# Gated attention levels: decay carried in place, one head's queries on GpSimd

**Profiler page.** The page is one execution under the profiler, slowest core; times in us unless marked ns, Lnnn a source line. Parts: engine busy times, 40 slices in busy tenths (PEclk is TensorE's granted clock), DMA queues, the critical chain, the costliest instruction groups (busy, mean ns, idle before and its releaser), DMA issues. The chain is left out here.

```text
span 1181.8 us, 16641 instructions; the slowest of 8 cores (1168.6 to 1181.8 us)
## 1 busy us (share of the span) xinstructions
PE 1032.4 (87%) x6470; PEld 850.0 (72%) x6470; DVE 652.1 (55%) x1222; ACT 444.4 (38%) x936; POOL 197.8 (17%) x226
## 2 busy tenths in 40 slices
PE   3799988887998798898999999986999568989997
PEld 1577888886897787795467788885466536989953
DVE  1463578694244789622694765556588873233311
ACT  3333342635263334422573232322477435022210
POOL 3000063641001647200202222100000000001100
PEclk9789999898999799899999999997999778978899
DMA  9902000012020000304503100452102154769900
GB/s 256 315 6 72 1 1 1 1 53 93 1 72 1 1 1 1 114 30 113 186 1 93 55 19 19 144 150 100 68 5 72 72 171 150 254 189 296 333 20 18
DMA packets 71661, 104.78 MB, mean 89 GB/s; under 512 B 11682, under 2 KB 38082, under 8 KB 71582
## 3 DMA queue, kind: packets, MB, share of 16 engines
q1 hardware_dynamic: 63998, 102.28, 26.9%
q10 hardware_dynamic: 7520, 1.42, 0.8%
q0 software_dynamic: 64, 0.02, 0.0%
HBM read 103.07 MB, written 0.64 MB: 88 GB/s over the span
## 5 line engine op out<-in xcount | busy, mean ns | idle before, releaser
L252 PE MATMUL banks<-chunk_hi,h_hi_at 128*128 128x256 f32 (+1 forms) x384 | 118.6, 309 | 6.7 <-DVE chunk_lo L351 2.5
L253 PE MATMUL banks<-chunk_lo,h_hi_at 128*128 128x256 f32 (+1 forms) x384 | 116.5, 303 | 0.0
L254 PE MATMUL banks<-chunk_hi,h_lo 128*128 128x256 f32 (+1 forms) x384 | 116.4, 303 | 0.0
L252 PE MATMUL banks<-h_hi_at,chunk_hi 128*128 128x512 f32 x224 | 94.8, 423 | 13.7 <-DVE h_lo L740 7.6
L2873 PE MATMUL banks<-ffn_inT,weights_at 128*128 128x130 f32 x704 | 91.3, 301 | 4.5 <-PEq L2736 4.5
L2873 PEld LDWEIGHTS banks<-ffn_inT,weights_at 128*128 128x128 f32 x704 | 91.1, 216 | 4.7 <-issue 4.7
L253 PE MATMUL banks<-h_lo,chunk_hi 128*128 128x512 f32 x224 | 91.7, 409 | 0.0
L254 PE MATMUL banks<-h_hi_at,chunk_lo 128*128 128x512 f32 x224 | 91.5, 409 | 0.0
L252 PEld LDWEIGHTS banks<-chunk_hi,h_hi_at 128*128 128x128 f32 x384 | 74.7, 195 | 11.9 <-issue 3.0
L253 PEld LDWEIGHTS banks<-chunk_lo,h_hi_at 128*128 128x128 f32 x384 | 74.5, 194 | 2.7 <-issue 0.2
L254 PEld LDWEIGHTS banks<-chunk_hi,h_lo 128*128 128x128 f32 x384 | 74.4, 194 | 2.5
(11 more groups left out here) (509 smaller groups left out, 2246.5 us busy)
## 6 DMA issues: line engine op xcount, KB each, us to landing
weights_at<-in_w_in SPq DMA_DIRECT2D x13, 2048.0 KB, 9.8
weights_at<-in_w_up SPq DMA_DIRECT2D x22, 1024.0 KB, 14.1
ada_weights<-in_w_ada SPq DMA_DIRECT2D x4, 2048.0 KB, 22.4
weights_at<-in_w_out SPq DMA_DIRECT2D x4, 2048.0 KB, 18.6
weights_at<-in_w_down SPq DMA_DIRECT2D x4, 2048.0 KB, 15.9
x_tile<-in_x SPq DMA_DIRECT2D x8, 512.0 KB, 16.0
ada_gate_weights<-in_w_ada SPq DMA_DIRECT2D x2, 2048.0 KB, 15.6
x_ring<-in_x SPq DMA_DIRECT2D x8, 512.0 KB, 3.5
```

What stands on the lines that cost most here:

```text
L252: nc.tensor.matmul(out, a_hi, b_hi, start=start, stop=False)
L253: nc.tensor.matmul(out, a_hi, b_lo, start=False, stop=False)
L254: return nc.tensor.matmul(out, a_lo, b_hi, start=False, stop=stop)
```

**Timings so far.**

| what | value |
|---|---|
| median of 3 runs | 1182.89 us (1182.11 to 1194.75) |
| the profiled execution | 1183.59 us; span of its slowest core 1181.8 us |
| busy: TensorE / VectorE / ScalarE / GpSimd | 1032.4 / 652.1 / 444.4 / 197.8 us |
| gla attention, both groups (152 to 282 us) | TensorE busy 107.3 us, granted clock 1.00 then 0.87 |
| hgrn attention, both groups (377 to 500 us) | TensorE busy 103.2 us, granted clock 0.86 then 0.91 |
| score products of two levels with one gap job between and no wait, start to start | 4.55 us (hgrn, 401.34 to 405.89 us) |
| one VectorE multiply of keys, 128x512 | 0.68 to 1.99 us |

**Computes.**

```python
b_cum = jnp.cumsum(g_c, axis=2)
diff = b_cum[:, :, :, None, :] - b_cum[:, :, None, :, :]
decay = jnp.exp(jnp.where(causal, diff, -jnp.inf))
scores = jnp.einsum('bhtd,bhsd,bhtsd->bhts', q_c, k_c, decay)
o_c = (jnp.einsum('bhts,bhsv->bhtv', scores, v_c)
       + jnp.einsum('bhtd,bhdv->bhtv', q_c * jnp.exp(b_cum), state))
b_last = b_cum[:, :, -1:, :]
state = (jnp.exp(b_last[:, :, 0, :, None]) * state
         + jnp.einsum('bhsd,bhsv->bhdv', k_c * jnp.exp(b_last - b_cum), v_c))
```

**Modification.** The levels run in the order 0 to 6. At level 0 each query is multiplied by the decay of its own step, and the keys are as they are. From then on keys and queries are carried in place: going to level l, the left halves of the blocks of level l-1 among the keys, and their right halves among the queries, are multiplied by one decay for each block of 2^(l-1) tokens. These block decays need few columns (1,008 for all levels together), so that a group has one exponential of 1,024 step decays and one of the block decays, where it had seven of 1,024 columns. There is one copy of keys and of queries: carrying to a level waits for the score products of the level ahead. VectorE carries keys and the queries of the first head, GpSimd the queries of the second. The two top levels, now last, are still copied by ScalarE. The diagonal products are written 64 columns wide. ScalarE's work at the end of the first group is put in another order.

```diff
+            def carry(g, l):
+
+                if l > 1:
+                    pool.wait_ge(block_decay, g + 1)
+                    pool.wait_ge(level_q2, 6 * g + l - 1)
+                pool.wait_ge(score, 2 * (7 * g + l))
+                queries, decay = carried_queries(1, l)
+                pool.tensor_tensor(queries, queries, decay, ALU.mult).then_inc(level_q2, 1)
...
-            pool.memset(Q[:, :, :, :], 0.0).then_inc(blank, 1)
-            pool.wait_ge(blank, 1)
+            for hh in range(2):
+                pool.memset(Q[64 - 64 * hh:128 - 64 * hh, hh, :], 0.0).then_inc(blank, 1)
+            pool.wait_ge(blank, 2)
             for g in range(2):
...
+                pool.wait_ge(step_decay, g + 1)
+                pool.tensor_tensor(Q[64:128, 1, :], D[64:128, 0:T], m.qT[64:128, g, :], ALU.mult).then_inc(first_q, 1)
...
             def start(g):
 
...
                 if g:
                     act.wait_ge(rec, NT)
                 nc.scalar.activation(dec, m.bT[:, g, :].rearrange("p (i t) -> p i t", t=P)[:, :, P - 1], ACT.Exp).then_inc(eb, 1)
-                exponential(7 * g)
-                exponential(7 * g + 1)
-
+                act.wait_ge(diff, DIFFS * (g + 1))
+                blocks = D[:, T:2 * T - (2 * T >> 6)]
+                nc.scalar.activation(blocks, blocks, ACT.Exp).then_inc(block_decay, 1)
+
+            steps(0)
             start(0)
...
-                act.wait_ge(diag, g + 1)
+                if g:
+                    act.wait_ge(o_mm, 4)
                 nc.scalar.activation(qe[:, :], m.bT[:, g, :], ACT.Exp).then_inc(eb, 1)
-                for j in range(2, 7):
-                    exponential(7 * g + j)
-                    if j < 4:
-                        keep_top(g, j - 2)
-                    if j >= 3:
-                        gap.store_act(act, g, j - 2)
-                if g:
+                for st in range(1, 5):
+                    gap.store_act(act, g, st)
+                if g == 0:
+                    steps(1)
+                else:
                     take_root(norm_parts[0][0])
-                gap.store_act(act, g, 7)
+                gap.store_act(act, g, 5)
+                keep_top(g, 5)
+                gap.store_act(act, g, 6)
+                keep_top(g, 6)
                 if g == 0:
                     start(1)
+                gap.store_act(act, g, 7)
...
                     for i in range(NT):
                         out = bank(base(s) + i // 4).rearrange("p (h i t) -> p h i t", h=2, i=4)[:, :, i % 4, :]
-                        ins = nc.tensor.matmul(out, C[:, l % 2, i * P:(i + 1) * P], Q[:, l % 2, :, i * 64:(i + 1) * 64],
-                                               start=True, stop=True)
+                        ends = Q[:, :, i * P:(i + 1) * P].rearrange("p h (n two t) -> p h n two t", two=2, t=1 << (st - 1))[:, :, :, 1, :]
+                        ins = nc.tensor.matmul(out, m.kT[:, g, i * P:(i + 1) * P], ends, start=True, stop=True)
...
-                def differences(j):
...
+                def differences():
+
+                    if g:
+                        dve.wait_ge(level_q, 6)
+                        dve.wait_ge(level_q2, 6)
+                    for l in range(1, 6):
+                        n = P >> l
+                        ends = b3.rearrange("p i (n t) -> p i n t", n=n)[:, :, :, (1 << l) - 1]
+                        out = block_decays(l).rearrange("p (i n) -> p i n", n=n)
+                        V.tensor_tensor(out[:, :, 1:n], ends[:, :, 1:n], ends[:, :, 0:n - 1], ALU.subtract).then_inc(diff, 1)
+                        V.tensor_copy(out[:, :, 0:1], ends[:, :, 0:1]).then_inc(diff, 1)
...
+                def carry(l):
+
+                    s, n = 1 << (l - 1), T >> l
+                    keys = m.kT[:, g, :].rearrange("p (n two t) -> p n two t", two=2, t=s)[:, :, 0, :]
+                    queries, before = carried_queries(0, l)
+                    decay = block_decays(l - 1).rearrange("p (n two) -> p n two", two=2)
+                    dve.wait_ge(score, 2 * (7 * g + l))
...
+                    V.tensor_tensor(keys, keys, decay[:, :, 1].unsqueeze(2).to_broadcast([P, n, s]), ALU.mult).then_inc(level_k, 1)
+                    V.tensor_tensor(queries, queries, before, ALU.mult).then_inc(level_q, 1)
...
+                if g == 0:
...
+                    first_queries()
                 dve.wait_ge(eb, 3 * g + 1)
                 V.tensor_tensor(ke[:, :], ke[:, :], m.kT[:, g, :], ALU.mult).then_inc(kd, 1)
-                differences(1)
-                if g == 0:
-                    V.memset(C[:, :, :], 0.0).then_inc(blank_keys, 1)
-                dve.wait_ge(blank_keys, 1)
-                keys(0)
-                differences(2)
+                differences()
+                if g:
+                    first_queries()
                 diagonal()
...
+                for l in range(1, 7):
+                    carry(l)
+                    if l < 6:
+                        pick(l - 1)
+                    if l in (1, 2, 3):
+                        states((range(0, 2), range(2, 5), range(5, NT - 1))[l - 1])
```

More of the change, by code:

```diff
@@ L945, in stage_gated_attention @@
     p = k.place
-    E = p(f"{nm}_decay", [P, 2, T], 160)
-    C = p(f"{nm}_level_keys", [P, 2, T], 168)
+    D = p(f"{nm}_block_decay", [P, 2 * T], 160)
+    qk = p(f"{nm}_qk", [P, T], 168)
     S = p(f"{nm}_scores", [P, 2, NT, P], 176)
@@ L954, in stage_gated_attention @@
     junk = p(f"{nm}_square_scratch", [P, 2, P], 220)
-    Q = p(f"{nm}_level_queries", [P, 2, 2, T // 2], 96)
-    own = k.small[:, 248:250]
+    Q = p(f"{nm}_level_queries", [P, 2, T], 96)
+    own = p(f"{nm}_head_rows", [P, 64], 7)
     dec, warmed = k.small[:, 80:88], k.small[:, 79:80]
@@ L960, in stage_gated_attention @@
     sname = lambda n: k.sem(f"{nm}_{n}")
-    diff, expd, level_k, level_q = sname("diff"), sname("exp"), sname("level_keys"), sname("level_queries")
+    diff, step_decay, block_decay = sname("block_diff"), sname("step_decay"), sname("block_decay")
+    first_q, level_k, level_q, level_q2 = sname("first_queries"), sname("level_keys"), sname("level_queries"), sname("level_queries_2")
     score, picked, prod, diag = sname("score"), sname("picked"), sname("qk"), sname("diagonal")
@@ L967, in stage_gated_attention @@
     norm_parts = (((0, 0, NT),), ((1, 0, NT // 2), (2, NT // 2, NT)))
-    cleared, blank_keys = sname("states_zeroed"), sname("level_keys_zeroed")
+    cleared = sname("states_zeroed")
     squares, gained, rec0, kept = sname("squares"), sname("gate_gained"), sname("state_head0"), sname("top_levels_kept")
@@ L972, in stage_gated_attention, with block_decays @@
     base = lambda s: 4 + 2 * (s % 2)
-    LEVELS = (6, 5, 0, 1, 2, 3, 4)
-    PICKS, KEPT = 1 + 4 * 5, 6
-    picks = lambda g, j: PICKS * g + 1 + 4 * (j - 1)
+    PICKS, KEPT, DIFFS = 1 + 4 * 5, 6, 10
+    picks = lambda g, l: PICKS * g + 1 + 4 * l
+    def block_decays(l):
+        at, n = 2 * T - (2 * T >> l), T >> l
+        return D[:, at:at + n]
     def halves(ap2d, h):
@@ L990, in _, with carried_queries @@
             k.w.load_up_to(sp, next_chunk)
+        def carried_queries(hh, l):
+            s, n = 1 << (l - 1), T >> l
+            rows = slice(64 * hh, 64 * hh + 64)
+            queries = Q[rows, hh, :].rearrange("p (n two t) -> p n two t", two=2, t=s)[:, :, 1, :]
+            decay = block_decays(l - 1)[rows, :].rearrange("p (n two) -> p n two", two=2)[:, :, 0]
+            return queries, decay.unsqueeze(2).to_broadcast([64, n, s])
         @block.gpsimd
         def _(pool):
+            def carry(g, l):
[5 more added lines that the diff above has]
+                pool.tensor_tensor(queries, queries, decay, ALU.mult).then_inc(level_q2, 1)
             def gain_gates(g, h):
@@ L1000, in gain_gates @@
                                    ALU.mult).then_inc(gained, 1)
-            pool.memset(Q[:, :, :, :], 0.0).then_inc(blank, 1)
-            pool.wait_ge(blank, 1)
+            for hh in range(2):
+                pool.memset(Q[64 - 64 * hh:128 - 64 * hh, hh, :], 0.0).then_inc(blank, 1)
+            pool.wait_ge(blank, 2)
             for g in range(2):
                 if g:
[L1006 to L1020, removed]
-                        if g:
-                            pool.wait_ge(o_mm, 4)
-                        pool.tensor_tensor(qe[:, :], m.qT[:, g, :], m.kT[:, g, :], ALU.mult).then_inc(prod, 1)
-                        if g == 0:
[L1025 to L1033, removed]
@@ new lines, in _ @@
+                    pool.wait_ge(qd, 1)
+                    pool.wait_ge(score, 14)
+                    pool.wait_ge(level_q2, 6)
+                pool.wait_ge(step_decay, g + 1)
+                pool.tensor_tensor(Q[64:128, 1, :], D[64:128, 0:T], m.qT[64:128, g, :], ALU.mult).then_inc(first_q, 1)
+                pool.wait_ge(first_q, 2 * (g + 1))
+                if g == 0:
+                    pool.tensor_tensor(qk[:, :], m.qT[:, 0, :], m.kT[:, 0, :], ALU.mult).then_inc(prod, 1)
```

(105 more changed lines are left out.)

**Outcome.** Run time went up by 0.51%.

The changed kernel takes 1195.5 us (median of 20 runs, 1191.5 to 1228.1) where the kernel before, measured with it, takes 1190.6 us. The ratio is 1.0051, with a 95% interval from 1.0035 to 1.0068: slower, by some 6 us, where 1173 us was forecast. In some executions the cores of one die are granted a lower clock and the time is longer; these are left out of all ratios, and of the medians of the experiments.)

What follows compares the result with a forecast made beforehand. TensorE was taken to bound both gated attentions; -13 us of waits, +9 us for the late store, -3 us for gla's stored output and -3 us of clock gave -10 us: 1173 us, range 1160 to 1186 us.

Steps and rivals of the forecast that it cites:

- TensorE bounds both attentions, and its waits for decayed keys are what can be won: In both gated attentions TensorE is the bound; its waits for decayed keys, 8.6 us in gla and 10.4 us in hgrn, are winnable.
- 6 of the 19 us of waits stay, 13 us are won: Of TensorE's waits for decayed keys in gla and hgrn, some 6 us stay as picks and states fill VectorE; 13 us won.
- the gap job of 2.9 us: At each level, VectorE's two multiplies and GpSimd's one must end within TensorE's gap job, about 2.9 us; that nearly fits.
- hgrn's first scores were to start 4.5 us sooner: At hgrn's start, a shorter chain ahead of the first scores, which waited 5.06 us, starts them some 4.5 us sooner.
- A new wait of about 4.5 us in each attention for the last store: ScalarE starts the second group ahead of its last gap store: a new wait of about 4.5 us per attention, 9 us in all.
- The wait of 3.2 us for gla's stored output goes away: In gla, the wait of 3.2 us for stored output goes away, as ScalarE is then free.
- The clock gives 3 us back: TensorE's clock, low behind the wait ahead of hgrn's first scores, should give 3 us back on balance.
- The other side: VectorE and GpSimd hold each other up, 1.5 us at 24 levels: about 1200 us; slower by over 1% had chance 0.09.

**Why the prediction was wrong.**

The change took 6 us more than the kernel before, where 10 us less were forecast. Two of its own choices cost more than the rest of it wins. **The main cause is GpSimd's work beside VectorE's carrying of keys and queries: GpSimd carries the second head's queries, and right behind them it multiplies the decayed queries.** When VectorE carries both heads, and GpSimd's multiply of decayed queries so comes behind the third level's carrying, the kernel took 0.9987 of the time before instead of 1.0056, 0.7% or 8 us less, and this is more than the whole loss. The run took both parts of GpSimd's work away from VectorE's side at once. The traces put the waits of TensorE on the second part: the four longest, 2.3 to 2.4 us, stand where VectorE's multiply of keys took 1.9 to 2.3 us, and not 0.69 us, beside the multiply of decayed queries. That this part alone would cost as much was not run.

The second cause is ScalarE's order of work: with only the last store of the first group put back ahead of the second group's start, the ratio was 1.0012 instead of 1.0056, 0.4% or 5 us. With both undone the kernel took 0.992 of the time before, 9 us less (4 to 14 us by the interval). So decay carried in place, with two exponentials for seven, wins 9 us when VectorE does all the carrying, close to the 10 us forecast for the whole; that the two numbers are close is partly luck, as the forecast had 9 us of cost for the store in it.

Step by step, as the prediction had it:

- **"TensorE bounds both attentions, and its waits for decayed keys are what can be won" held.** The differences between the runs within the attentions show in these waits, in the waits for ScalarE and for the next weights, and in the clock behind them.
- **"6 of the 19 us of waits stay, 13 us are won" failed; this is the step that turned the sign.** 17.3 us stayed. There were two errors in it.
  - The carrying was taken to fit into the gap job of 2.9 us with little left over. (The job is that long: it starts 1.70 us after the scores, though their row gives 1.95 us to the last end.) The prediction did see that the two engines slow each other down, and gave a range of 0.7 to 2.0 us for a multiply, but it put that into the unlikely case. In the changed kernel VectorE's two carry operations of a level took 1.11 + 1.07 us on average in gla and 1.05 + 1.33 us in hgrn. With VectorE carrying everything, three operations took 3 x 0.69 = 2.07 us. GpSimd's help did not shorten VectorE's work at all. What the prediction left out is what GpSimd does next. At the third level, where VectorE comes late because it also has the states to do, its multiply of keys ran beside GpSimd's multiply of decayed queries (2.37 us) and took 1.9 to 2.3 us. A wait of 2.3 to 2.4 us stood there in each of the four groups, 9.5 of the 12.5 us of waits for VectorE's queries, and it fell to 1.3 to 1.8 us when that multiply came later and VectorE carried everything. What is left then, 13.7 us with the waits ahead of the first scores, comes with carrying in place as it stands; no run gave keys and queries a second copy.
  - hgrn's first scores were to start 4.5 us sooner. Counted from the stage's first VectorE operation they started 8.8 us in (373.00 to 381.77), where it had been 10.3 us (377.89 to 388.22): 1.6 us sooner. They waited for GpSimd's first multiply of queries, 64x1024, and this took 5.73 us beside VectorE's operations, where the same operation took 2.77 us in gla.
- **"A new wait of about 4.5 us in each attention for the last store" held.** It was 4.3 and 4.6 us, where it had been 0.6 and 0.8 us before, so 7.5 us more in all where 9 us stood in the sum. In hgrn the store ended 7.2 us after the last scores (424.56 to 431.77 us), where 7.5 us was forecast.
- **"The wait of 3.2 us for gla's stored output goes away" held**, and it came back with 3.0 us when the store was put back.
- **"The clock gives 3 us back" failed in sign.** Behind the new wait of 4.60 us TensorE ran at the lower of its two levels, at a granted clock of 0.51, and hgrn's output products took 9.6 us instead of 5.3 us; in gla they took 8.5 us instead of 6.8 us behind the wait of 4.3 us. Over both attentions TensorE stood idle for 4.5 us more than before and the attentions took 5.6 us more (medians of 8 cores), so the clock gave nothing back. A forecast of a new wait of this length should have had its slow stretch behind it in the sum as well; the kernel before already showed one, with scores of 3.78 us behind a wait of 5.06 us. The page TensorE: Matmul & The Clock Gate of the Trainium skill (What's actually happening) gives 1.2 GHz as the level of an idle or cold TensorE, and the trace agrees: the scores behind hgrn's output products took 3.73 us, and 2.02 us elsewhere.
- **The other side was seen with its mechanism, not with its size.** The prediction named the two engines holding each other up at every level, with 1.5 us at 24 levels, as the way to a slower kernel. The mechanism is what happened, but the waits came at fewer places, 7 for VectorE's queries, 12.5 us in all, and the longest of them beside a GpSimd multiply that the same scores do not release.

How much of GpSimd's 8 us is wait and how much is clock was only read from traces. With the store put back, the waits for queries fell by 3.6 us (17.3 to 13.7 us) when VectorE took the work over, and the time by 0.9%, some 11 us. The rest fits the clock. The granted clock over hgrn (median of 8 cores) rose from 0.91 to 0.97. The scores behind the third level's waits in hgrn took 2.9 to 3.2 us on 5 of the 8 cores and 2.02 us on the other 3; with VectorE carrying, behind waits of 1.3 to 1.5 us, they took 2.02 us on all 8. No run held the clock still, so this split stays argued.

The size of each cause has a loose end as well. In the two attentions alone, undoing GpSimd's part saved 5.1 us and putting the store back 3.3 us, each from the change. The later stages, which no edit touches, also differed between executions: they took 672.4 us for the change, 672.8 us with the store put back and 668.4 us with VectorE carrying and the store left last (medians of 8 cores of one execution each, on one chip). Whether that last difference comes from the edit, no run shows.

**What to carry to other kernels.**

Before work is shared between VectorE and GpSimd, look at whether the same event releases both and whether both read SBUF: a VectorE operation of 0.69 us that runs beside a GpSimd one of 1.5 us may cost as much as the work that was handed over. Look also at what the other engine's queue starts next: a multiply of 2.37 us on GpSimd made VectorE's operation of 0.69 us 1.9 to 2.3 us long, at the level where VectorE was already late. When a store that another engine waits for stands in one queue with the preparation of the next group, put the store first: of the preparation here, ScalarE's own work took 2.3 us and its wait for VectorE 4.0 us. And price a new wait of TensorE with the stretch behind it: 4.6 us of wait made 4.3 us more of products, and more than 4 us on each of the eight cores.

**What the runs showed of the hardware.**

A multiply on GpSimd of the same size took 2.40 to 2.77 us at three places and 5.73 us at hgrn's start, beside a row of short VectorE operations, of which one copy of 8 columns took 2.33 us instead of 0.16 us:

```profile
379.25 0.23 DVE L1287 TENSOR_TENSOR hgrn_block_decay<-hgrn_bT 128x56 f32<-128x56 f32 x1
379.42 2.33 DVE L1288 COPY hgrn_block_decay<-hgrn_bT 128x8 f32<-128x8 f32 x1
...
375.99 5.73 POOL L1033 TENSOR_TENSOR hgrn_level_queries<-hgrn_block_decay,hgrn_qT 64x1024 f32<-64x1024 f32 x1
```

So it seems that each engine can be the one that is held up: VectorE's operations ran at their usual length from 375.36 us to 379.42 us while GpSimd's one multiply, begun at 375.99 us, lasted, and then a copy ended with it (381.75 us, and GpSimd at 381.72 us). From 379.42 to 381.72 us is 2.30 us, about what GpSimd's multiply takes elsewhere; that it stood until then is argued, not shown.

The clock behind one and the same wait differs from core to core. With the store put back, hgrn's first scores waited 2.15 us on one core and 2.85 or 2.86 us on the other seven; the diagonal products behind them took 3.51 us on 5 cores and 1.89 us on 3, and hgrn took 112.4 us on the fastest core and 117.7 us on the slowest, at granted clocks of 0.96 and 0.91 and with the same 17.0 us of idle time of TensorE. So the clock alone can make 5 us in this stage. With VectorE carrying as well, they took 1.89 to 2.23 us on all 8. Why the diagonal products there are short on every core, behind a wait of the same 2.85 us, no run shows.
